# Even layer: the order of the last attention heads and the sample scores on three engines; feed-forward: ScalarE's order for the third unit

### What is the reference?

```python
def sink_attention(q, k, v, mask, sinks):
    s = jnp.einsum('...qhgd,...khd->...hgqk', qg, k).astype(jnp.float32) * (hd ** -0.5)
    s = jnp.where(mask, s, -jnp.inf)
    m = jnp.maximum(jnp.max(s, axis=-1), sink)
    p = jnp.exp(s - m[..., None])
    p = p / (jnp.sum(p, axis=-1) + jnp.exp(sink - m))[..., None]
    o = jnp.einsum('...hgqk,...khd->...qhgd', p.astype(v.dtype), v)
...
    g = jax.nn.gelu(y, approximate=False)                     # end of s5_mixer
    out = g * jax.nn.sigmoid(g @ w_glu.astype(jnp.float32) + b_glu.astype(jnp.float32))
...
    mixed = jnp.concatenate([attn, ssm_out.astype(attn.dtype)], axis=-1)
    return mixed @ w_out, ...                                  # end of even_mixer
...
def swiglu(h, wg, wu, wd):
    return (jax.nn.silu(h @ wg) * (h @ wu)) @ wd
```

### Which lines change?

TensorE: `sample_scores(0)` moves from unit 7 to unit 6, `gated(3)` from behind unit 7 to before `values(7)`, and the samples' transposes and values of the second group move among the output panels. ScalarE: three gelus move from unit 3 to the end of unit 2, the fourth to the middle of unit 3; `exps(8)` and `sigmoids(3)` move into units 6 and 7. VectorE: from unit 3 on `normed(u + 1)` stands before `maxima(u + 2)` and before `low_out(u)`; `take_probs` stands before `glu_out`; the low part of weight panel 11 moves from unit 5 to unit 7; `maxima(9)` goes before `take_probs(8)`. Feed-forward, ScalarE alone: unit 2 is written out by hand, in an order that has `copy_a1(2)` before `silu_upper(1)`.

```diff
@@ even layer, TensorE
             if u < 6:
                 scores(u + 2)
+            if u == 6:
+                sample_scores(0)
             if u == 7:
-                sample_scores(0)
+                gated(3)
             values(u)
             if u == 4:
                 states()
                 keep_clock(7, 10)
-        gated(3)
         sample_scores(1)
...
         pe.wait_ge(S["ex"], 10)
-        panel(EVEN_OUT + 1, 0, 3, a=y, order=order)
+        panel(EVEN_OUT + 1, 0, 1, a=y, order=order)
         sample_transposes(1)
+        panel(EVEN_OUT + 1, 1, 3, a=y, order=order)
+        sample_values(1)
         panel(EVEN_OUT + 1, 3, 4, a=y, order=order)
-        sample_values(1)
         panel(EVEN_OUT, 4, a=y, before=first_out, order=order)
@@ even layer, ScalarE
+        def gelu(m):
+            act.wait_ge(S["up"], 2 * m + 2)
+            act.activation(B.up[m][:], B.up[m][:], ACT.Gelu).then_inc(S["gelu"], 1)
...
             if u != 4:
                 take_probs(u)
+            if u == 3:
+                gelu(3)
+            if u == 7:
+                sigmoids(3)
             high_out(u)
             if u >= 5:
                 high_s5(u - 5)
-            if u < 6:
+            if u < 7:
                 exps(u + 2)
-            if u == 3:
-                for m in range(4):
-                    act.wait_ge(S["up"], 2 * m + 2)
-                    act.activation(B.up[m][:], B.up[m][:], ACT.Gelu).then_inc(S["gelu"], 1)
-        exps(8)
-        sigmoids(3)
+            if u == 2:
+                for m in range(3):
+                    gelu(m)
         high_s5(3)
@@ even layer, VectorE
-            if u >= 5:
-                glu_out(u - 5)
             take_probs(u)
             if u < 4:
                 take_columns(u)
             if u == 0:
                 rope(4)
-            if u < 6:
+            if u >= 5:
+                glu_out(u - 5)
+            if u >= 3:
+                normed(u + 1)
+            if u < 7:
                 maxima(u + 2)
-            if u == 7:
-                maxima(8)
             low_out(u)
...
-            if u < 7:
+            if u < 3:
                 normed(u + 1)
...
-            if u in (4, 5):
-                split_lo_of(dve, 6 + u)
-        normed(8)
+            if u == 4:
+                split_lo_of(dve, 10)
+            if u == 7:
+                split_lo_of(dve, 11)
         glu_out(3)
         low_s5(3)
+        maxima(9)
         take_probs(8)
-        maxima(9)
         normed(9)
@@ feed-forward, ScalarE
         high24(2)
+        copy_a1(2)
         silu_upper(1)
+        silu_lower(1)
+        high22(2)
+        copy_v(2)
+        hidden_high(PLAIN + 1)
+        high11(3)
+        high12(3)
+        copy_p5(2)
+        high31(3)
+        copy_u3(2)
+        high24(3)
+        silu_upper(2)
...
-            for u in range(max(u0, 2), u1):
+            for u in range(max(u0, 3), u1):
```

### Where does the old version spend its time?

The page is one execution under the profiler, slowest core; times in us unless marked ns, Lnnn a source line. Parts: engine busy times, 40 slices in busy tenths (PEclk is TensorE's granted clock), DMA queues, the critical chain, the costliest instruction groups (busy, mean ns, idle before and its releaser), DMA issues. The chain is left out here.

```text
span 1290.5 us, 24016 instructions
## 1 busy us (share of the span) xinstructions
PE 1256.0 (97%) x9787; PEld 1204.6 (93%) x9787; DVE 885.4 (69%) x1362; ACT 583.7 (45%) x1050; POOL 152.8 (12%) x154
## 2 busy tenths in 40 slices
PE   7999889999999999999999999999999999999998
PEld 6987667999999999999999999999999999999998
DVE  5889774779757874786863434386798478747853
ACT  6433453245535552464434344642455246534542
POOL 3990001600000000002500000015100000000000
PEclk9999899999999999999999999999999999999999
DMA  7457010342332323232252122123523323242323
GB/s 186 117 66 157 21 54 5 95 122 75 106 111 76 101 76 112 77 97 77 78 145 53 53 67 69 52 70 112 148 75 91 109 73 108 74 128 83 99 63 106
DMA packets 235365, 115.69 MB, mean 90 GB/s; under 512 B 35124, under 2 KB 233224, under 8 KB 235224
## 3 DMA queue, kind: packets, MB, share of 16 engines
q1 hardware_dynamic: 232840, 113.46, 32.0%
q10 hardware_dynamic: 2416, 0.70, 0.5%
HBM read 107.77 MB, written 7.38 MB: 89 GB/s over the span
## 5 line engine op out<-in xcount | busy, mean ns | idle before, releaser
L2211 PE MATMUL ps<-ff_xh,ff_h 128*128 128x272 f32 x720 | 208.4, 289 | 3.9 <-ACT ff_a L2611 2.8
L2212 PE MATMUL ps<-ff_xl,ff_h 128*128 128x272 f32 x720 | 208.7, 290 | 0.0
L2213 PE MATMUL ps<-ff_xh,ff_l 128*128 128x272 f32 x720 | 207.7, 288 | 0.0
L2211 PEld LDWEIGHTS ps<-ff_xh,ff_h 128*128 128x128 f32 x720 | 135.7, 188 | 5.6 <-issue 3.9
L2213 PEld LDWEIGHTS ps<-ff_xh,ff_l 128*128 128x128 f32 x720 | 135.6, 188 | 0.0
L2212 PEld LDWEIGHTS ps<-ff_xl,ff_h 128*128 128x128 f32 x720 | 135.2, 188 | 0.0
L2108 DVE TENSOR_TENSOR wlo<-wraw,whi 128x1024 fp32r<-128x1024 f32 (+1 forms) x60 | 74.0, 1233 | 26.1 <-ACT whi L2103 25.7
L3024 PE MATMUL ps<-xh,whi 128*128 128x272 f32 x400 | 87.1, 299 | 0.0
L2103 ACT CAST whi<-wraw 128x1024 fp32r<-128x1024 f32 (+1 forms) x60 | 59.9, 998 | 59.6 <-PE ps L2213 59.4
L2211 PE MATMUL ps<-ff_xh,ff_tails 128*128 128x272 f32 x288 | 83.2, 289 | 0.0
L2212 PE MATMUL ps<-ff_xl,ff_tails 128*128 128x272 f32 x288 | 83.1, 289 | 0.0
(11 more groups left out here) (636 smaller groups left out, 3532.7 us busy)
## 6 DMA issues: line engine op xcount, KB each, us to landing
ff_raw<-in_w_up SPq DMA_DIRECT2D x72, 256.0 KB, 3.3
ff_raw<-in_w_gate SPq DMA_DIRECT2D x72, 256.0 KB, 4.3
wraw<-in_w_down SPq DMA_DIRECT2D x64, 256.0 KB, 3.1
wraw<-in_w_in_odd SPq DMA_DIRECT2D x48, 256.0 KB, 3.1
wraw<-in_w_down SPq DMA_DIRECT2D x32, 192.0 KB, 2.7
wraw<-in_w_in_even SPq DMA_DIRECT2D x20, 256.0 KB, 4.6
wraw<-in_w_gate SPq DMA_DIRECT2D x16, 256.0 KB, 3.2
wraw<-in_w_up SPq DMA_DIRECT2D x16, 256.0 KB, 3.0
```

The lines of the kernel that those rows point to most:

```text
L2211: pe.matmul(out, hi, xh, start=first, stop=False, skip_group_check=onto)
L2212: pe.matmul(out, hi, xl, start=False, stop=False, skip_group_check=onto)
L2213: return pe.matmul(out, lo, xh, start=False, stop=last, skip_group_check=onto)
```

### How long did it take before?

| what | value |
| --- | --- |
| median of 3 runs (lowest to highest) | 1294.43 us (1294.43 to 1296.52) |
| the profiled execution, its time and its span | 1292.33 us, 1290.5 us |
| TensorE (PE) busy over the span | 1256.0 us, 97% |
| VectorE (DVE), ScalarE (ACT), GpSimd (POOL) busy | 885.4, 583.7, 152.8 us |
| mean granted TensorE clock | 0.996 |
| 140 to 160 us: PE, DVE, ACT busy of 20 us | 18.95, 15.14, 8.79 |
| 160 to 180 us | 18.33, 15.19, 14.04 |
| 180 to 200 us | 17.49, 13.61, 9.79 |
| 200 to 220 us | 18.26, 6.07, 4.56 |
| 320 to 340 us (feed-forward, units 1 and 2) | 17.70, 19.69, 13.14 |

### What was predicted before the run?

The prediction took TensorE to set the order throughout, with gaps as late semaphores. Feed-forward minus 2.8 us and even layer plus 0.5 us gave net minus 2.3 us, 1292.3 us, range 1289.3 to 1295.6.

### Faster or slower?

The kernel needs nearly the same time, 0.46% less.

| | before | changed |
| --- | --- | --- |
| median of 14 runs each, side by side | 1294.43 us | 1287.43 us |
| lowest | 1289.45 us | 1285.88 us |
| ratio of the changed kernel to the one before | | 0.9954, 95% interval 0.9939 to 0.9969 |
| the profiled execution: its time, its span | 1292.33, 1290.5 us | 1286.16, 1284.2 us |
| TensorE busy in it | 1256.0 us | 1254.5 us |

The change makes the kernel faster by 0.46%, 6 us by the ratio (4.0 to 7.9 us by its interval). One of the 14 runs of the kernel before took 4279.49 us, for a reason that no trace here shows; the median is 1294.43 us with it and without it.

What follows compares the result with a forecast made beforehand.

Steps and rivals of the forecast that it cites:

- the feed-forward term: Third unit of both feed-forward phases: TensorE's 1.4 us wait for the first product's copy goes in each, minus 2.8 us.
- The reason given for the feed-forward: Third unit on ScalarE: first copy goes first, weight parts are ready, later copies keep slack, so the whole 1.4 us goes.
- Even layer: Even layer's new orders: losses of some 5.5 us against gains of about 5, plus 0.5 us.
- The three waits that were to go: Even layer, TensorE: waits of 1.3 us for at_p, 1.7 us for at_pt and 0.9 us, removed or hidden.
- The three named losses: Even layer: some 1.3 us behind gelus, state copies about 2 us later, about 2 us for first sample probabilities.
- VectorE's chain at the end of the even layer: Even layer's end: split, last gated unit and second sample maxima precede first sample probabilities; TensorE waits about 2 us.
- The way to a slower kernel: Gelu delay and late state copies carry through, feed-forward gap moves to next operand: about 1297 us; slower by over 0.2%: 0.13.

### Why was the prediction wrong, and in what it was right?

The measured outcome is a kernel faster by 6 us (0.9954, 0.9939 to 0.9969), and its main cause is the feed-forward part, ScalarE's order for the third unit: alone it measured 0.9975 (0.9956 to 0.9994), while the even layer's part alone measured 0.9989 (0.9974 to 1.0003). The new order copies the third unit's first and sixth product ahead of the casts for the next unit, so that TensorE no longer waits for either copy, 1.97 us in each of the two phases.

The times scatter with the clock that TensorE was granted, so the parts are clearer at one clock. A straight line through the 79 timed executions whose clock is on record, with one slope for all kernels (it came out at 1.04 us for each 0.001 of mean granted clock), gives at a clock of 0.996, each time with a standard error of 0.2 to 0.4 us and each difference with one of 0.4 us:

| kernel | at clock 0.996 | against before |
| --- | --- | --- |
| before | 1291.2 us | |
| feed-forward part alone | 1287.5 | -3.7 |
| even layer's part alone | 1290.5 | -0.8 |
| both, the changed kernel | 1286.8 | -4.5 |
| the first copy moved alone | 1291.7 | +0.5 |

The two parts add up, and the traces give the same: 3.9 us for the feed-forward and 0.6 us for the even layer. The prediction's net of -2.3 us stands against -4.5 us here: the feed-forward term was 1.1 us too small, and the even layer's was 1.1 us off, with the wrong sign. (From 1294.43 us a net of -2.3 us gives 1292.1 us, not the 1292.3 us of the prediction; that slip is the smallest part of the miss.)

- **Feed-forward: the gain was put at 1.4 us in each phase. This term failed, and it was mis-sized: it measured 1.97 us in each phase, 3.9 us in both, by laying the starts of the same matmuls side by side.** The prediction took this gain from one wait of TensorE, 1.4 us, for the copy of the third unit's first product. Two things were missing. The row of the waits gives the idle time up to the end that the profile gives the matmul before (0.29 us long), but matmuls follow each other every 0.13 us here, so 0.16 us of each such wait are not in the row; a listed wait of 1.41 us thus cost 1.56 us. And there was a second wait, for the copy of the sixth product, listed as 0.2 us in the same view, which cost another 0.4 us.
- **The reason given for the feed-forward, that the first copy goes first and the later copies keep slack, holds for the order as changed, where TensorE waits for neither copy, but not for that move.** With the first copy moved alone the kernel took 1296.05 us against 1293.96 us (1.0014, 0.9995 to 1.0033): the 1.4 us turned into a wait of 1.8 us in each phase for the copy two products later, which stood behind three casts of 0.62, 0.61 and 1.04 us for the next unit. The gain comes from having both copies ahead of those casts. The prediction had counted the first alone.
- **Even layer: plus 0.5 us was forecast, minus 0.6 us came.** The named waits went and the named losses came, but the sum had the wrong sign. The three waits that were to go, for the normalised probabilities (1.3 us), for the seventh unit's transposed ones (1.7 us) and for the samples' (0.9 us), went, and with them 0.8 and 0.7 us, 5.4 us in all against about 5 forecast. The three named losses came, each smaller than forecast: the wait behind the gelus was 1.05 us (forecast 1.3), the one for the state copies grew by 1.3 us (forecast 2), the one for the first sample probabilities was 1.73 us (forecast 2). So the named losses were 4.1 us and not 5.3. Waits of 0.5 and 0.3 us for VectorE were not forecast and made up part of that by chance. In sum 5.8 us of listed waits became 5.2.
- **VectorE's chain at the end of the even layer, with a weight split put into it, was named as a loss, and it is one.** With one weight split of 1.22 us moved back from the end of that chain to a gap of VectorE, the stretch up to the output projection was 1.1 us shorter than in the changed kernel.
- **The way to a slower kernel, with the feed-forward's gap moving to the next operand, did not happen in the changed kernel.** It is what the first copy alone does.

What the two terms do not explain: 6.3 us lie between the two profiled executions, and 4.5 us between the kernels. The profiled execution of the kernel before lost 0.76 us ahead of all that the change touches, and 0.87 us in one wait of the first feed-forward phase, where ScalarE stood for a weight load:

```profile
316.47 0.62 ACT L2573 CAST ff_h<-ff_raw 128x512 fp32r<-128x512 f32 x1 [0.82 <-DMA ff_raw<-in_w_gate]
```

Neither belongs to the change: with only the feed-forward part or only the first copy changed, so with the even layer as it was, the trace lacks that wait too, and is 1.51 and 0.75 us ahead where the last S5 output product is done. What the 0.76 us ahead of the change are was not followed further. The other 1.5 us, between the ratio's 6 and these 4.5 us, are inside the ratio's interval of 4.0 to 7.9 us. The mean clock was 0.9943 in the changed kernel's 14 runs and 0.9938 in the 29 runs of the kernel before beside the experiments, which by the line is worth 0.5 us; that the changed kernel owes it to the change was not shown, and where the rest comes from stays open.

### What carries over to other kernels?

When a wait ends on a copy that frees an accumulator, follow the consumer to its next two or three such waits before booking the gain: if the next copy stands behind the same work, the gap only moves. Price a listed wait of TensorE by the shift between two traces at the same matmul, not by its idle figure, which was 0.16 us short for one of the two waits here and 0.2 us for the other. Before putting work at the end of an engine's chain, look for a gap of that engine earlier: 1.2 us of split cost nothing in one place and 1.1 us in the other.

### What did the runs show of the hardware?

TensorE's granted clock fell to half in short stretches, and not at the same places in executions whose programs are the same there. All six traces have one at 129 to 131 us. Behind 150 us the kernel before, the changed kernel, the one with the feed-forward part alone and the one with the split put back have none until their last few microseconds; the one with the even layer's part alone has one, at 826 us; the one with only the first copy moved has four, at 201, 341, 679 and 832 us, which put it back by 8.5 us in sum. In the kernel with only the first copy moved, the windows ahead of one such stretch, across it and behind it (PE, PEld, DVE, ACT, POOL, clock, DMA share, GB/s):

```profile
334.00:340.00 6.00, 4.33 (x35) 4.10 (x33) 5.91 (x12) 4.26 (x9) 0.00 (x0) 1.00 0.00 1
340.00:345.00 5.00, 4.84 (x26) 4.84 (x27) 4.10 (x7) 2.26 (x5) 0.00 (x0) 0.66 0.00 0
345.00:351.00 6.00, 6.00 (x50) 6.00 (x49) 3.07 (x7) 1.84 (x4) 0.00 (x0) 1.00 0.30 88
```

The clock of 0.66 over 5 us is a mix of 2.4 and 1.2 GHz, and that stretch put the execution back by 1.5 us against the kernel before; the one at 201 us put it back by 2.6 us. In the 6 us ahead of the stretch at 341 us TensorE had been idle for 1.67 us. But ahead of the one at 826 us, which cost 3.0 us, TensorE had been busy for 5.85 of 6 us, with many small matmuls of 32x32 and 64x64 among them. The times of one kernel scatter by up to 10 us, more than the whole effect of this change, and most of that goes with the clock: the standard deviation within a kernel is 2.7 us, and 1.1 us about the line above.

A switch of ScalarE's function table cost its own 1.28 us and nothing more: in the changed kernel the activation before the load ends at 155.53 us, the load runs from 155.55 to 156.83, and the gelu starts at 156.84. The Trainium skill, in ScalarE: Activation LUTs, under "What ACT_TABLE_LOAD costs", gives about 1283 ns for the load, with which this trace agrees, and about 1380 ns more for a drain, 2.66 us in all; this trace shows no such second part, and here the measurement decides.
